# Up-projection: blocks evicted and cast ahead of the weight casts; one identity matrix for all stages of a hybrid decoder layer

## The chip, the cores and the metric

The kernel runs on the eight cores of one Trainium2 chip, one launch for the whole step. Its time is the device time, in microseconds (us), of the slowest core. A core has five engines that run side by side and meet at semaphores: TensorE (PE in the rows, its weight loads PEld), VectorE (DVE), ScalarE (ACT), GpSimd (POOL) and SyncE (SP, which issues most transfers).

## The reference, cut to what matters

One inference step of a decoder layer with d_model 1024: 2048 prompt tokens and eight sample sequences of eight tokens. Each core computes 256 prompt tokens and one sample sequence, so 264 columns (`MINE`) pass through the dense layers.

```python
h = rmsnorm(x, g_pre_mix)
qa, ka, va, oa, ig, lf, qb, kb, vb, qc, kc, vc = project(h, w_in, b_igate, b_fgate)
h_a, y_b, y_c, state = mixer(qa, ka, va, ig, lf, qb, kb, vb, qc, kc, vc, b_sb)
x = x + rmsnorm(merge(h_a, oa, y_b, y_c, g_mlstm, w_out, x.dtype), g_post_mix)
u = jax.nn.relu(jnp.einsum('btd,df->btf', rmsnorm(x, g_pre_mlp), w_up))
x = x + rmsnorm(jnp.einsum('btf,fd->btd', jnp.square(u), w_down), g_post_mlp)
```

The mixer has three parts: an mLSTM (4 heads), a dilated window attention (6 heads) and a stick-breaking attention (6 heads).

## The kernel before, in words

The program is a row of six stages, one Python function each, with a barrier of all engines between them: `project_phase` (lines 145 to 920: norm, the combined input projection, keys and values to scratch in HBM), `mlstm_prompt_phase` (923), `stick_prompt_phase` (1264), `dilated_prompt_phase` (1482), `sample_phase` (1803) and `mlp_phase` (from 2393: output projection, up-projection, down-projection). In each stage every engine has a program of its own, written out by hand in one order; an engine runs it in that order and stops at each `wait_ge` until the semaphore has the count.

**The MLP stage.** All products are made of a high and a low part in fp32r: three matmuls for each pair, high x high, high x low, low x high (`product`, lines 2616 to 2619). So each weight block, 128 x 2048 numbers or 1 MB, passes through four steps: SyncE loads it into a slot `WR` (line 2464), ScalarE rounds it into `WH` (`high`, 2504), VectorE subtracts to get `WL` (`low`, 2560, in place over `WR`), TensorE multiplies. There are `RW` = 5 slots; the load of block b waits until TensorE has done with block b - 5. The blocks are numbered: 4 of the output projection (`OUTS`), then 16 of the up-projection (`UPS`), then 16 of the down-projection. Below, up-block b means block `OUTS` + b.

The up-projection has KF = 32 outputs f of 128 features; up-block b holds outputs 2b and 2b + 1 (`GRP` = 2). An output takes 8 x 3 matmuls of 264 columns into one of 6 PSUM banks (`RING`), so a block is 48 matmuls. Output f goes through four small instructions:

- VectorE takes relu and the norm's factor out of the bank into one of three buffers `RT` (line 2600), which frees the bank;
- GpSimd squares it in place (line 2495);
- ScalarE rounds it into `UH` (`hidden`, line 2521);
- VectorE subtracts into `UL` (`hidden_low`, line 2590).

TensorE may begin the first output of up-block b + 3 when output 2b has left its bank (`left`, n - 6) and when `WL` of up-block b + 3 is there. Up-blocks 0 and 1 are computed together before the norm's factor is known (`grown_together`), up-block 2 follows, and the loop over f starts when that factor `RS` is there (`rs_ok` 2, written by ScalarE at line 2511). In that loop the order is, before the change, with `AHEAD` = 3:

```python
            for f in range(KF):              # ScalarE
                if f % GRP == 0:
                    high(OUTS + f // GRP + AHEAD)
                hidden(f)
            for f in range(KF):              # VectorE
                if f % GRP == 0:
                    low(OUTS + f // GRP + AHEAD)
                done(dve, KD + f)
                if f >= 3:
                    dve.wait_ge(ul_ok, f - 2)
                dve.scalar_tensor_tensor(out=RT[f % 3][:, :], ...)
                if f:
                    hidden_low(f - 1)
```

So at the head of each pair (f = 2b) both engines first take the weights of up-block b + 3. The down-projection follows without a barrier: 8 outputs of 32 x 3 matmuls, whose first output reads `UH` and `UL` of f = 0, 1, ... 31 in that order, and needs the weights of up-numbering 16 (for f below 16) and 17.

**The stage heads.** Each of five stages builds a 128 x 128 identity of its own on GpSimd (a memset and an affine_select), for transposes by TensorE: in mLSTM lines 984 and 989, in stick-breaking 1316 and 1319, in the dilated stage 1531 and 1533, in the sample stage 1960 and 1962. TensorE's program waits for it as its first step in these four. Stick-breaking's GpSimd also builds a causal mask (1317, 1321) and copies both to fp32r (`ident_r`, `mask_r`, lines 1324 and 1325), then zeroes a buffer (1327); its TensorE waits for the copies. In mLSTM GpSimd scales `KX` (993) after its constants and multiplies `OX` (999) later; SyncE's queue carries that stage's loads, the loads of the next stage, and last the stores of the state (lines 978 and 979).

Of the kernel before, what the change touches and what calls it, by code (L numbers as in the profile page):

```python
# [17 lines left out]
F32 = mybir.dt.float32  # L18
F32R = mybir.dt.float32r
# [6 lines left out]
P = 128  # L26
# [118 lines left out]
def project_phase(nc, A, S, O, stored_ok, kept, stick):  # L145
# [12 lines left out]
    with ExitStack() as ctx:  # L158
# [6 lines left out]
        ident = m.sb("ident", [P, P])  # L165
# [757 lines left out]
def mlstm_prompt_phase(nc, A, S, O, Y, stored_ok, ahead, kept):  # L923
# [6 lines left out]
    with ExitStack() as ctx:  # L930
# [6 lines left out]
        ident, mask = (m.sb(x, [P, P]) for x in ("ident", "mask"))  # L937
# [155 lines left out]
        def _(pe):  # L1093
            pe.wait_ge(consts, 2)
# [86 lines left out]
class StickInputs:  # L1181
# [17 lines left out]
    def keep(self, nc, ctx, after):  # L1199

        assert after.late_first == self.first, (after.late_first, self.first)
        sb = lambda name, shape: ctx.enter_context(nc.sbuf_tensor(name, shape, F32))
        sb("pc_places", [P, (self.end - nc.sbuf_base) // 4])
        assert nc.sbuf_base == self.end
        self.UC, self.bsb = sb("ma_UC", [P, HA, P]), sb("pc_bsb", [P, HC])
# [58 lines left out]
def stick_prompt_phase(nc, A, S, O, Y, stored_ok, ins_, ahead):  # L1264
# [20 lines left out]
    with ExitStack() as ctx:  # L1285
# [8 lines left out]
        ident, mask = m.sb("ident", [P, P]), m.sb("mask", [P, P])  # L1294
        ident_r, mask_r = (m.sb(x, [P, P], F32R) for x in ("ident_r", "mask_r"))
# [5 lines left out]
        consts, nb_ok, edge_ok, pads_ok = (m.sem(x) for x in ("consts", "nb_ok", "edge_ok", "pads_ok"))  # L1301
# [13 lines left out]
        def _(pool):  # L1315
            pool.memset(ident[:, :], 0.0)
            pool.memset(mask[:, :], 0.0).then_inc(consts, 1)
            pool.wait_ge(consts, 1)
            pool.affine_select(out=ident[:, :], in_=ident[:, :], compare_op=ALU.not_equal, fill=1.0, base=0,
                               pattern=[[-1, P]], channel_multiplier=1)  # L1320
            pool.affine_select(out=mask[:, :], in_=mask[:, :], compare_op=ALU.is_gt, fill=NEG, base=0,
                               pattern=[[-1, P]], channel_multiplier=1).then_inc(consts, 1)
            pool.wait_ge(consts, 2)
# [107 lines left out]
        def _(pe):  # L1431
            pe.wait_ge(consts, 3)
# [59 lines left out]
def dilated_prompt_phase(nc, A, S, O, Y, ins_, ahead):  # L1492
# [12 lines left out]
    with ExitStack() as ctx:  # L1505
# [10 lines left out]
        ident = m.sb("ident", [P, P])  # L1516
# [4 lines left out]
        consts = m.sem("consts")  # L1521
# [7 lines left out]
        @block.gpsimd  # L1529
        def _(pool):  # L1530
            pool.memset(ident[:, :], 0.0).then_inc(consts, 1)
            pool.wait_ge(consts, 1)
            pool.affine_select(out=ident[:, :], in_=ident[:, :], compare_op=ALU.not_equal, fill=1.0, base=0,
                               pattern=[[-1, P]], channel_multiplier=1).then_inc(consts, 1)
# [83 lines left out]
        def _(pe):  # L1618
# [60 lines left out]
            pe.wait_ge(consts, 2)  # L1679
# [123 lines left out]
def sample_phase(nc, A, S, O, Y, stored_ok, ins_, ahead):  # L1803
# [10 lines left out]
    with ExitStack() as ctx:  # L1814
# [12 lines left out]
        ident, ones = m.sb("ident", [P, P]), m.sb("ones", [P, P])  # L1827
# [49 lines left out]
        built, pads, q_in, ident_ok = (m.sem(x) for x in ("built", "pads", "q_in", "ident_ok"))  # L1877
# [81 lines left out]
        def _(pool):  # L1959
            pool.memset(ident[:, :], 0.0).then_inc(ident_ok, 1)  # L1960
            pool.wait_ge(ident_ok, 1)
            pool.affine_select(out=ident[:, :], in_=ident[:, :], compare_op=ALU.not_equal, fill=1.0, base=0, pattern=[[-1, P]], channel_multiplier=1).then_inc(ident_ok, 1)
# [270 lines left out]
        def _(pe):  # L2233
            pe.wait_ge(ident_ok, 2)
# [158 lines left out]
def mlp_phase(nc, A, S, O, Y, stored_ok, ins_):  # L2393
# [8 lines left out]
    with ExitStack() as ctx:  # L2402
# [97 lines left out]
        def _(act):  # L2500
# [54 lines left out]
        def _(dve):  # L2555
# [38 lines left out]
            for f in range(KF):  # L2594
                if f % GRP == 0:
                    low(OUTS + f // GRP + AHEAD)
# [4 lines left out]
                if f:  # L2601
                    hidden_low(f - 1)
            hidden_low(KF - 1)
# [91 lines left out]
def build(nc, A, O):  # L2695
# [11 lines left out]
    with ExitStack() as ctx:  # L2707
        Y = ctx.enter_context(nc.sbuf_tensor("mixed", [P, KD, MINE], F32))
        kept = Carried(nc, nc.sbuf_base - 4 * KD * MINE)
        stick = StickInputs(nc, nc.sbuf_base + DilatedInputs.EARLY)  # L2710
        project_phase(nc, A, S, O, stored_ok, kept, stick)

        sample, mlp = SampleInputs(nc), MlpInputs(nc)
        with ExitStack() as dilated_ctx:
            dilated = DilatedInputs(nc, dilated_ctx)
            with ExitStack() as stick_ctx:
                stick.keep(nc, stick_ctx, dilated)
                mlstm_prompt_phase(nc, A, S, O, Y, stored_ok, stick, kept)
                stick_prompt_phase(nc, A, S, O, Y, stored_ok, stick, dilated)
            dilated_prompt_phase(nc, A, S, O, Y, dilated, sample)  # L2720
        sample_phase(nc, A, S, O, Y, stored_ok, sample, mlp)
# [94 lines left out]
```

## Time and profile before

| what | value |
|---|---|
| three runs of the kernel before, us | 962.92, 965.40, 966.65 (median 965.40) |
| the profiled execution, its own time | 960.83 us |
| its span on the slowest core, core 1 | 958.8 us |
| spans of the eight cores | 943.8 to 958.8 us |
| mean granted TensorE clock of core 1 | 0.945 |
| TensorE busy in the span | 863.1 us (90%) |
| VectorE, ScalarE, GpSimd busy | 423.1, 368.9, 183.7 us |

Times in rows are microseconds from the span's start, on core 1. Busy time of TensorE is modelled, since matmuls overlap; what a matmul costs in a stream is the distance between two starts. The granted clock is 1.00 at 2.4 GHz and 0.50 at 1.2 GHz. A row's square bracket gives the idle time of its engine just before it and what ended that.

### The profile page before, as it was taken

The page shows a single profiled execution, that of the slowest core. Times are in us where ns is not written, and L with a number is a line of the kernel's source. Part 1 is how long each engine was busy: PE and PEld are TensorE (multiplying, and loading weights), DVE is VectorE, ACT ScalarE, POOL GpSimd, SP SyncE. Part 2 cuts the span into 40 slices and gives each one's busy share as a digit, 9 for nine tenths or more (in the row PEclk, how much of TensorE's full clock was granted, in tenths as well). Part 3 has the DMA queues.
Part 4 walks back from the last instruction along what each step waited for, and adds up shares of the span by engine and source line. Part 5 has one row for each costly group of instructions (what it writes and reads, how often), then busy time and mean ns, then how long its engine had stood idle before and what let it go on. Part 6 is the DMA issues. An engine that isn't in the chain of part 4 may idle for free. (4 is left out here: it accounts for less than half of the span.)

```text
span 958.8 us, 15479 instructions; the slowest of 8 cores (943.8 to 958.8 us)
## 1 busy us (share of the span) xinstructions
PE 863.1 (90%) x6265; PEld 806.8 (84%) x6265; DVE 423.1 (44%) x741; ACT 368.9 (38%) x614; POOL 183.7 (19%) x230
## 2 busy tenths in 40 slices
PE   5999999999999998999549998977687899989995
PEld 4999889998789998999438997865477899989995
DVE  4433133202532002205368985666753755666322
ACT  6663221311213112215248772444654444335321
POOL 2883000000000000000145661020313222220000
PEclk7999999999999999899669999988998899999998
DMA  8632434624456136428699903729537244444521
GB/s 211 196 95 98 120 92 121 190 83 118 93 124 198 69 94 212 111 54 277 157 265 236 232 4 71 223 77 345 187 103 251 88 176 175 153 157 163 189 89 46
DMA packets 84030, 142.49 MB, mean 149 GB/s; under 512 B 30518, under 2 KB 69528, under 8 KB 75256
## 3 DMA queue, kind: packets, MB, share of 16 engines
q1 hardware_dynamic: 73608, 117.61, 42.6%
q0 software_dynamic: 1616, 16.25, 4.9%
q10 hardware_dynamic: 8736, 7.65, 2.7%
q8 instruction: 50, 0.82, 0.3%
q14 instruction: 20, 0.16, 0.1%
HBM read 112.25 MB, written 35.50 MB: 154 GB/s over the span
## 5 line engine op out<-in xcount | busy, mean ns | idle before, releaser
L865 PE MATMUL pj_PP<-pj_WH,pj_XHf 128*128 128x384 f32 (+2 forms) x448 | 143.7, 321 | 11.3 <-DVE pj_XLf L642 11.2
L866 PE MATMUL pj_PP<-pj_WL,pj_XHf 128*128 128x384 f32 (+2 forms) x448 | 141.1, 315 | 0.0
L867 PE MATMUL pj_PP<-pj_WH,pj_XLf 128*128 128x384 f32 (+2 forms) x448 | 140.9, 314 | 0.0
L2560 DVE TENSOR_TENSOR ml_WL<-ml_WR,ml_WH 128x2048 fp32r<-128x2048 f32 x35 | 80.6, 2307 | 86.5 <-ACT ml_WH L2504 86.5
L2617 PE MATMUL ml_PP<-ml_IH,ml_WH 128*128 128x264 f32 x320 | 94.0, 294 | 10.0 <-DVE ml_IL L2585 3.7
L865 PEld LDWEIGHTS pj_PP<-pj_WH,pj_XHf 128*128 128x128 f32 x448 | 86.9, 194 | 14.2 <-DVE pj_WL L635 9.5
L2618 PE MATMUL ml_PP<-ml_IL,ml_WH 128*128 128x264 f32 x320 | 92.3, 288 | 0.0
L2619 PE MATMUL ml_PP<-ml_IH,ml_WL 128*128 128x264 f32 x320 | 92.2, 288 | 0.0
L635 DVE SCALAR_TENSOR_TENSOR pj_WL<-pj_WR,pj_g_pre,pj_WH 128x384 fp32r<-128x384 f32 (+2 forms) x72 | 36.5, 572 | 117.1 <-ACT pj_WH L515 109.9
L866 PEld LDWEIGHTS pj_PP<-pj_WL,pj_XHf 128*128 128x128 f32 x448 | 87.1, 195 | 0.0
L867 PEld LDWEIGHTS pj_PP<-pj_WH,pj_XLf 128*128 128x128 f32 x448 | 86.9, 194 | 0.0
L2617 PE MATMUL ml_PP<-ml_UH,ml_WH 128*128 128x264 f32 x256 | 73.8, 288 | 3.0 <-DVE ml_UL L2590 2.8
L2504 ACT ACTIVATE ml_WH<-ml_WR 128x2048 fp32r<-128x2048 f32 x34 | 64.7, 1907 | 23.3 <-DMA ml_WR<-in_w_down 9.8
L2618 PE MATMUL ml_PP<-ml_UL,ml_WH 128*128 128x264 f32 x256 | 73.2, 286 | 0.0
L2617 PEld LDWEIGHTS ml_PP<-ml_IH,ml_WH 128*128 128x128 f32 x320 | 62.0, 194 | 13.2 <-issue 8.0
L2619 PE MATMUL ml_PP<-ml_UH,ml_WL 128*128 128x264 f32 x256 | 73.1, 286 | 0.0
L803 PE MATMUL pj_PP<-pj_XHf,pj_WH 128*128 128x512 f32 (+1 forms) x192 | 70.3, 366 | 0.0
L805 PE MATMUL pj_PP<-pj_XHf,pj_WL 128*128 128x512 f32 (+1 forms) x192 | 69.7, 363 | 0.0
L804 PE MATMUL pj_PP<-pj_XLf,pj_WH 128*128 128x512 f32 (+1 forms) x192 | 69.7, 363 | 0.0
L589 ACT ACTIVATE pj_KH<-pj_KS 128x512 fp32r<-128x512 f32 (+1 forms) x36 | 20.4, 566 | 118.7 <-DVE pj_KS L676 96.8
L563 ACT ACTIVATE pj_VS<-pj_PP,pj_rs 128x384 f32<-128x384 f32 (+2 forms) x54 | 28.1, 542 | 95.5 <-PE pj_PP L867 64.5
L2618 PEld LDWEIGHTS ml_PP<-ml_IL,ml_WH 128*128 128x128 f32 x320 | 62.0, 194 | 0.0
(444 smaller groups left out, 1955.9 us busy)
## 6 DMA issues: line engine op xcount, KB each, us to landing
ml_WR<-in_w_up SPq DMA_DIRECT2D x16, 1024.0 KB, 5.4
ml_WR<-in_w_down SPq DMA_DIRECT2D x16, 1024.0 KB, 4.8
pj_XRf<-in_x_turned ACTq DMA_DIRECT2D x6, 1024.0 KB, 8.7
pb_K<-scratch_kX SPq DMA_DIRECT2D x12, 512.0 KB, 9.1
scratch_kX<-pj_KH SPq DMA_DIRECT2D x18, 256.0 KB, 3.3
scratch_kX<-pj_KL SPq DMA_DIRECT2D x18, 256.0 KB, 4.2
pc_K<-scratch_kX SPq DMA_DIRECT2D x8, 512.0 KB, 18.5
ml_WR<-in_w_out SPq DMA_DIRECT2D x4, 1024.0 KB, 9.2
```

The source lines that it names most:

```text
L635: dve.scalar_tensor_tensor(out=part(WL, s, k, 0, n), in0=part(WR, s, k, 0, n), scalar=g_pre[:, k:k + 1], in1=part(WH, s, k, 0, n).bitcast( ...
L803: pe.matmul(out, hi, tokens(XH, k, a, e), start=(k == 0), stop=False)
L804: pe.matmul(out, hi, tokens(XL, k, a, e), start=False, stop=False)
L805: ins = pe.matmul(out, lo, tokens(XH, k, a, e), start=False, stop=(k == KD - 1))
L865: pe.matmul(out, tokens(XH, *x), hi, start=(k == 0), stop=False)
L866: pe.matmul(out, tokens(XH, *x), lo, start=False, stop=False)
L867: return pe.matmul(out, tokens(XL, *x), hi, start=False, stop=(k == KD - 1))
L2504: act.activation(WH[b % RW][:, :], WR[b % RW][:, :], ACT.Copy).then_inc(wh_ok, 1)
L2560: dve.tensor_tensor(WL[b % RW][:, :], WR[b % RW][:, :], WH[b % RW][:, :].bitcast(F32), ALU.subtract).then_inc(wl_ok, 1)
L2617: pe.matmul(out, hi, xh, start=first, stop=False)
L2618: pe.matmul(out, hi, xl, start=False, stop=False)
L2619: return pe.matmul(out, lo, xh, start=False, stop=last)
```

## The change

In the up-projection ScalarE rounds output 2b first and then the weights of up-block b + 3; VectorE evicts outputs 2b and 2b + 1, makes `UL` of 2b, and subtracts the weights of up-block b + 3 then. One identity is allocated for the whole program and built once, in the projection stage; the other stages read it. Stick-breaking's mask and the two fp32r copies are made by GpSimd in the mLSTM stage, behind the scaling of `KX`.

```diff
 # mlp_phase, ScalarE
             for f in range(KF):
+                hidden(f)
                 if f % GRP == 0:
                     high(OUTS + f // GRP + AHEAD)
-                hidden(f)
 # mlp_phase, VectorE
             for f in range(KF):
-                if f % GRP == 0:
-                    low(OUTS + f // GRP + AHEAD)
                 done(dve, KD + f)
...
                 if f:
                     hidden_low(f - 1)
+                if f % GRP == 1:
+                    low(OUTS + f // GRP + AHEAD)
             hidden_low(KF - 1)
 # build
+        ident = ctx.enter_context(nc.sbuf_tensor("ident", [P, P], F32))
 # mlstm_prompt_phase, GpSimd
             pool.memset(mask[:, :], 0.0)
-            pool.memset(ident[:, :], 0.0)
...
             pool.affine_select(out=mask[:, :], in_=mask[:, :], compare_op=ALU.is_ge, fill=NEG, base=0,
-                               pattern=[[1, P]], channel_multiplier=-1)
-            pool.affine_select(out=ident[:, :], in_=ident[:, :], compare_op=ALU.not_equal, fill=1.0, base=0,
-                               pattern=[[-1, P]], channel_multiplier=1).then_inc(consts, 1)
+                               pattern=[[1, P]], channel_multiplier=-1).then_inc(consts, 1)
             pool.memset(VX[:, :, :, HD:E1], 1.0).then_inc(vx_ok, 1)
             pool.wait_ge(kx_in, 16)
             pool.tensor_tensor(KX[:, :, :, :], KX[:, :, :, :], ks[...], ALU.mult).then_inc(kw_ok, 1)
+            pool.memset(later[:, :], 0.0).then_inc(consts, 1)
+            pool.wait_ge(consts, 3)
+            pool.affine_select(out=later[:, :], in_=later[:, :], compare_op=ALU.is_gt, fill=NEG, base=0,
+                               pattern=[[-1, P]], channel_multiplier=1).then_inc(consts, 1)
+            pool.tensor_copy(ahead.ident_r[:, :], ident[:, :])
+            pool.wait_ge(consts, 4)
+            pool.tensor_copy(ahead.mask_r[:, :], later[:, :])
 # mlstm_prompt_phase, TensorE
-            pe.wait_ge(consts, 2)
 # stick_prompt_phase, GpSimd
-            pool.memset(ident[:, :], 0.0)
-            pool.memset(mask[:, :], 0.0).then_inc(consts, 1)
...
-            pool.tensor_copy(ident_r[:, :], ident[:, :])
-            pool.tensor_copy(mask_r[:, :], mask[:, :]).then_inc(consts, 1)
 # stick_prompt_phase, TensorE
-            pe.wait_ge(consts, 3)
 # dilated_prompt_phase, GpSimd and TensorE
-            pool.memset(ident[:, :], 0.0).then_inc(consts, 1)
...
-            pe.wait_ge(consts, 2)
 # sample_phase, GpSimd and TensorE
-            pool.memset(ident[:, :], 0.0).then_inc(ident_ok, 1)
...
-            pe.wait_ge(ident_ok, 2)
```

## Rows read from the trace of the kernel before

**Rows 1.** The page's groups by line: line, names, count, busy, mean, idle before, releaser.
```profile
L2560 DVE TENSOR_TENSOR ml_WL<-ml_WR,ml_WH 128x2048 fp32r<-128x2048 f32 x35 | 80.6, 2307 | 86.5 <-ACT ml_WH L2504 86.5
```

**Rows 2.** The chain that ended last, one period of the up-projection: start, us, what.
```profile
779.04 0.44 DVE ml_RT L2600
779.55 1.34 POOL ml_RT L2495 x2
780.91 0.42 ACT ml_UH L2521
...
785.38 0.44 DVE ml_RT L2600
```

**Rows 3.** Timeline of the next period: start, us, engine, line, what [idle before].
```profile
785.96 0.36 PE L2617 MATMUL ml_PP<-ml_IH,ml_WH 128*128 128x264 f32 x1 [0.30 <-DVE ml_RT L2600]
...
786.67 0.42 ACT L2521 ACTIVATE ml_UH<-ml_RT 128x264 fp32r<-128x264 f32 x1 [3.52 <-POOL ml_RT L2495]
...
787.25 0.43 ACT L2521 ACTIVATE ml_UH<-ml_RT 128x264 fp32r<-128x264 f32 x1 [0.16 <-POOL ml_RT L2495]
...
787.58 1.90 ACT L2504 ACTIVATE ml_WH<-ml_WR 128x2048 fp32r<-128x2048 f32 x1
...
789.52 2.29 DVE L2560 TENSOR_TENSOR ml_WL<-ml_WR,ml_WH 128x2048 fp32r<-128x2048 f32 x1 [1.96 <-ACT ml_WH L2504]
```

**Rows 4.** Timeline of ScalarE in the down-projection: evictions of two neighbouring outputs.
```profile
889.45 0.39 ACT L2516 ACTIVATE ml_SQ<-ml_PP 128x264 f32<-128x264 f32 x1 [4.85 <-PE ml_PP L2619]
...
901.05 0.39 ACT L2516 ACTIVATE ml_SQ<-ml_PP 128x264 f32<-128x264 f32 x1 [4.87 <-PE ml_PP L2619]
```

**Rows 5.** Timelines by engine at the head of the loop over f.
```profile
761.81 0.42 ACT L2511 ACTIVATE ml_RS<-ml_RS 128x264 f32<-128x264 f32 x1
...
764.14 2.29 DVE L2560 TENSOR_TENSOR ml_WL<-ml_WR,ml_WH 128x2048 fp32r<-128x2048 f32 x1 [4.69 <-ACT ml_WH L2504]
766.47 0.77 DVE L2600 SCALAR_TENSOR_TENSOR ml_RT<-ml_PP,ml_RS 128x264 f32<-128x264 f32 x2
...
767.05 0.36 PE L2617 MATMUL ml_PP<-ml_IH,ml_WH 128*128 128x264 f32 x1
```

**Rows 6.** Timeline of TensorE from the down-projection's first matmul to its end.
```profile
849.28 0.39 PE L2617 MATMUL ml_PP<-ml_UH,ml_WH 128*128 128x264 f32 x1 [0.20 <-DVE ml_RT L2600]
...
862.31 0.39 PE L2617 MATMUL ml_PP<-ml_UH,ml_WH 128*128 128x264 f32 x1 [2.05 <-DVE ml_UL L2590]
...
863.71 0.59 PE L2617 MATMUL ml_PP<-ml_UH,ml_WH 128*128 128x264 f32 x1 [0.77 <-DVE ml_UL L2590]
...
947.25 1.13 PE L2657 MATMUL ml_NP<-ml_SQ,ml_ones 128*128 128x264 f32 x3
```

**Rows 7.** Windows: stretch, length, busy time of each engine, granted clock, DMA share, GB/s.
```profile
864.00:866.00 2.00, 2.00 (x10) 2.00 (x10) 0.63 (x2) 2.00 (x2) 0.00 (x0) 0.50 0.03 8
```

**Rows 8.** Timelines by engine at the heads of stick-breaking and of the dilated stage.
```profile
491.76 0.20 POOL L1316 MEMSET pc_ident<- 128x128 f32 x1 [4.69 <-POOLq L112]
...
493.44 0.69 PE L1177 MATMUL pc_ZP<-pc_K,pc_QH 128*128 128x384 f32 x1 [5.62 <-POOL pc_mask_r L1325]
...
496.22 0.95 DVE L1405 TENSOR_TENSOR_SCAN pc_PR<-pc_R,pc_BY 128x384 f32<-128x384 f32 x1 [1.91 <-ACT pc_R L1361]
...
590.33 0.20 POOL L1531 MEMSET pb_ident<- 128x128 f32 x1 [12.14 <-POOLq L112]
...
591.03 0.69 PE L1631 MATMUL pb_ZN<-pb_K,pb_QH 128*128 128x384 f32 x1 [2.15 <-POOL pb_ident L1533]
```

**Rows 9.** Timelines by engine in mLSTM and at the head of the sample stage.
```profile
475.68 1.41 POOL L999 TENSOR_TENSOR ma_OX<-ma_OX,ma_gm 128x256 f32<-128x256 f32 x2 [6.24 <-DMA ma_gm<-in_g_mlstm]
...
489.88 0.62 SPq L979 DMA_DIRECT2D out_p_n<-ma_UC  x1
...
640.85 0.18 DVE L2088 SCALAR_TENSOR_TENSOR sa_lf<-sa_f,sa_nf 8x4 f32<-8x4 f32 x1 [0.22 <-ACT sa_nf L2003]
```

**Rows 10.** The page's DMA issues: what, count, KB each, median us to landing.
```profile
ml_WR<-in_w_up SPq DMA_DIRECT2D x16, 1024.0 KB, 5.4
```

More of the change, by code:

```diff
@@ L142, in __init__, with project_phase @@
         self.tri = at("tri", [P, P], 1928)
-def project_phase(nc, A, S, O, stored_ok, kept, stick):
+def project_phase(nc, ident, A, S, O, stored_ok, kept, stick):
     CH = 512
@@ L164, in project_phase @@
         SS = m.sb("SS", [P, KD, DT])
-        ident = m.sb("ident", [P, P])
         ones = m.sb("ones", [P, P])
@@ L920, in _, with mlstm_prompt_phase @@
                             update(u - start_of[s] - 1)
-def mlstm_prompt_phase(nc, A, S, O, Y, stored_ok, ahead, kept):
+def mlstm_prompt_phase(nc, ident, A, S, O, Y, stored_ok, ahead, kept):
     with ExitStack() as ctx:
@@ L936, in mlstm_prompt_phase @@
         gm = m.sb("gm", [P, HA, HD])
-        ident, mask = (m.sb(x, [P, P]) for x in ("ident", "mask"))
+        mask, later = (m.sb(x, [P, P]) for x in ("mask", "later"))
         eps = m.sb("eps", [P, 1])
@@ L1204, in keep @@
         assert nc.sbuf_base == self.end
+        self.ident_r, self.mask_r = (ctx.enter_context(nc.sbuf_tensor(f"pc_{x}", [P, P], F32R)) for x in ("ident_r", "mask_r"))
         self.UC, self.bsb = sb("ma_UC", [P, HA, P]), sb("pc_bsb", [P, HC])
@@ L1261, in far_values, with stick_prompt_phase @@
             sp.dma_start(self.VF[g][:, c, :, :], rows).then_inc(self.vf_in[g], 16)
-def stick_prompt_phase(nc, A, S, O, Y, stored_ok, ins_, ahead):
+def stick_prompt_phase(nc, ident, A, S, O, Y, stored_ok, ins_, ahead):
     CH, NCH = 512, SEQ // 512
@@ L1293, in stick_prompt_phase @@
         YS = m.sb("YS", [P, PAIRS, OT, P])
-        ident, mask = m.sb("ident", [P, P]), m.sb("mask", [P, P])
-        ident_r, mask_r = (m.sb(x, [P, P], F32R) for x in ("ident_r", "mask_r"))
+        ident_r, mask_r = ins_.ident_r, ins_.mask_r
         bsb, nbsb = ins_.bsb, m.sb("nbsb", [P, HC])
@@ L1300, in stick_prompt_phase @@
         BY = m.ps("BY", [P, CH])
-        consts, nb_ok, edge_ok, pads_ok = (m.sem(x) for x in ("consts", "nb_ok", "edge_ok", "pads_ok"))
+        nb_ok, edge_ok, pads_ok = (m.sem(x) for x in ("nb_ok", "edge_ok", "pads_ok"))
         b_in = ins_.b_in
@@ L1315, in _ @@
         def _(pool):
-            pool.memset(ident[:, :], 0.0)
-            pool.memset(mask[:, :], 0.0).then_inc(consts, 1)
[L1318 to L1323, printed above, removed]
-            pool.tensor_copy(ident_r[:, :], ident[:, :])
-            pool.tensor_copy(mask_r[:, :], mask[:, :]).then_inc(consts, 1)
             pool.memset(PR[NCH % 2][:, :, :, :], 0.0).then_inc(pads_ok, 1)
@@ L1489, in _, with dilated_prompt_phase @@
                 ins.then_inc(o_ok, 1)
-def dilated_prompt_phase(nc, A, S, O, Y, ins_, ahead):
+def dilated_prompt_phase(nc, ident, A, S, O, Y, ins_, ahead):
     CH = 512
@@ L1515, in dilated_prompt_phase @@
         YS = m.sb("YS", [P, PAIRS, 2, P])
-        ident = m.sb("ident", [P, P])
         ZF = [m.ps(f"ZF{i}", [P, CH]) for i in range(NZ)]
@@ L1520, in dilated_prompt_phase @@
         YP = [m.ps(f"YP{i}", [P, CH]) for i in range(2)]
-        consts = m.sem("consts")
         k_in = [ins_.k0_in, ins_.k1_in, m.sem("k_in2")]
@@ L1530, in _ @@
         def _(pool):
-            pool.memset(ident[:, :], 0.0).then_inc(consts, 1)
-            pool.wait_ge(consts, 1)
-            pool.affine_select(out=ident[:, :], in_=ident[:, :], compare_op=ALU.not_equal, fill=1.0, base=0,
-                               pattern=[[-1, P]], channel_multiplier=1).then_inc(consts, 1)
             pool.wait_ge(far_ok, N // PAIRS)
@@ L1800, in low, with sample_phase @@
         return dve.tensor_tensor(self.WL[b][:, :], self.WR[b][:, :], self.WH[b][:, :].bitcast(F32), ALU.subtract)
-def sample_phase(nc, A, S, O, Y, stored_ok, ins_, ahead):
+def sample_phase(nc, ident, A, S, O, Y, stored_ok, ins_, ahead):
     HT_, HW = 2 * DT, 32
@@ L1826, in sample_phase @@
         VX = m.sb("VX", [DT, HA, E1])
-        ident, ones = m.sb("ident", [P, P]), m.sb("ones", [P, P])
+        ones = m.sb("ones", [P, P])
         tri, last, maska = (m.sb(x, [DT, DT]) for x in ("tri", "last", "maska"))
@@ L1875, in sample_phase @@
         ZP = m.ps("ZP", [P, 3 * 512])
-        built, pads, q_in, ident_ok = (m.sem(x) for x in ("built", "pads", "q_in", "ident_ok"))
+        built, pads, q_in = (m.sem(x) for x in ("built", "pads", "q_in"))
         pk_in = [m.sem(f"pk_in{G}") for G in range(GROUPS - 1)] + [ins_.newest_in]
@@ L1959, in _ @@
         def _(pool):
-            pool.memset(ident[:, :], 0.0).then_inc(ident_ok, 1)
-            pool.wait_ge(ident_ok, 1)
-            pool.affine_select(out=ident[:, :], in_=ident[:, :], compare_op=ALU.not_equal, fill=1.0, base=0, pattern=[[-1, P]], channel_multiplier=1).then_inc(ident_ok, 1)
             for x, v in ((ones, 1.0), (tri, 1.0), (last, 1.0), (maska, 0.0), (eps, EPS), (BY, 0.0)):
@@ L2710, in build @@
         stick = StickInputs(nc, nc.sbuf_base + DilatedInputs.EARLY)
-        project_phase(nc, A, S, O, stored_ok, kept, stick)
+        project_phase(nc, ident, A, S, O, stored_ok, kept, stick)
         sample, mlp = SampleInputs(nc), MlpInputs(nc)
@@ L2717, in build @@
                 stick.keep(nc, stick_ctx, dilated)
[L2718 to L2721, printed above, removed]
+                mlstm_prompt_phase(nc, ident, A, S, O, Y, stored_ok, stick, kept)
+                stick_prompt_phase(nc, ident, A, S, O, Y, stored_ok, stick, dilated)
+            dilated_prompt_phase(nc, ident, A, S, O, Y, dilated, sample)
+        sample_phase(nc, ident, A, S, O, Y, stored_ok, sample, mlp)
         mlp_phase(nc, A, S, O, Y, stored_ok, mlp)
```

## The prediction

> **What bounds the kernel now.** I read the page's groups first. The reader is to see that VectorE's subtraction of weight blocks sits idle for 86.5 us in front of ScalarE's rounding [rows 1]; in a kernel whose TensorE is busy nine tenths of the time, this is the one large wait that looks like a ring between two engines. Next I read the chain of waits. Through the up-projection it hardly touches TensorE. It goes round: eviction of output 2b, two squarings on GpSimd, the rounding of output 2b + 1, the rounding of a weight block, its subtraction, and the next eviction, one turn from 779.04 to 785.38, that is 6.34 us [rows 2]. What TensorE itself needs for a turn comes from the down-projection, where it never waits: 96 matmuls in 901.05 - 889.45 = 11.60 us [rows 4], so 0.1208 us each and 5.80 us for the 48 of an up-block. TensorE loses 0.54 us in each block, and the timeline shows where: it stands 0.30 us idle by the modelled ends, released by the eviction of output 2b [rows 3], which had to wait for the weights. The bound of this stage is the ring, not the array.
>
> The windows and the timelines then show the rest. Behind the last up-block TensorE waits for the last `UL`, 2.05 and 0.77 us [rows 6], and after that the granted clock is 0.50, the lower level of 1.2 GHz [rows 7]. At the heads of stick-breaking and of the dilated stage TensorE's first matmul is released by GpSimd's constants [rows 8].
>
> **The ring after the change.** Measured from the start of output 2b's eviction (785.38), the rounding of 2b starts 786.67 - 785.38 = 1.29 later, that of 2b + 1 787.25 - 785.38 = 1.87 later [rows 2, 3]. The weight rounding follows 0.33 behind the rounding ahead of it (787.58 - 787.25), the subtraction 1.94 behind that, and the next eviction 6.34 - 1.87 - 0.33 - 1.94 = 2.20 behind that. The change puts the weights behind the rounding of 2b instead of 2b + 1, so the turn becomes 1.29 + 0.33 + 1.94 + 2.20 = 5.76 us. No instruction is added or removed: VectorE, ScalarE and GpSimd do the same work for each pair. 5.76 is just under TensorE's 5.80, so TensorE becomes the bound, with next to nothing to spare.
>
> What is queued behind the new waits: on ScalarE the rounding of 2b + 1 now stands behind 1.90 us of weight rounding, so `UL` of 2b + 1 comes late, but its buffer is wanted again only three outputs on. On VectorE the eviction of 2b + 2 stands behind the subtraction, and TensorE has that bank filled a block earlier. What is late next is `WL` of up-block b + 3 itself: it ends last now, where the eviction did. No transfer is moved by hand; SyncE's loads wait for TensorE's blocks and come earlier with it.
>
> **The head of the loop costs something.** Before, block 3's weights are subtracted at 764.14 and TensorE starts block 3 at 767.05 [rows 5]. Now output 0 goes first. The factor is there at 761.81 + 0.42 = 762.23; I take 762.4 for the eviction (an estimate, allowing about 0.2 for the signal). Then 1.29 + 0.33 + 1.94 = 3.56 to the subtraction, 765.96, plus 2.29 is 768.25, plus 0.15 (785.38 + 0.44 to 785.96 in [rows 2, 3]) is 768.40 for TensorE. Block 3 starts 1.35 us later than now.
>
> **The thirteen blocks 3 to 15.** Before: 849.28 - 767.05 = 82.23 us [rows 5, 6]. After: 13 x 5.80 = 75.40, so the down-projection starts at 768.40 + 75.40 = 843.80 instead of 849.28: 5.48 us gained.
>
> **The tail.** Before, the down-projection takes 947.25 - 849.28 = 97.97 us [rows 6], against 768 x 0.1208 = 92.80: 5.17 lost to the two waits, the restarts and the half clock. After, the subtractions are 5.76 apart from 765.96, so those of numbering 17 and 18 start at 846.60 and 852.36, and the second ends at 854.65 with `UL` of output 31 right behind it, ready about 855.0 + 0.15. TensorE reaches output 31 at 843.80 + 31 x 3 x 0.1208 = 855.03. I put 0.2 us of wait there, so 4.97 of the 5.17 go. MLP together: 5.48 + 4.97 = 10.45 us. The lower bound for this term: if TensorE stops briefly at every block because the ring has jitter, say 0.17 a block (as much as the signal's 0.15 and a little, an estimate), it is 2.2 less, 8.2.
>
> **The stage heads.** Stick-breaking's GpSimd starts at 491.76 and TensorE is released at 493.44 [rows 8]. Without the constants TensorE can start about 0.1 after the stage, so 1.55 us earlier; its operands were loaded in the stage before. VectorE's first scan waited 1.91 idle for ScalarE, which waited for TensorE, so VectorE has room for the whole 1.55, by 0.36. The stage behind is a pipeline of its engines, so I carry all of it to the end: 1.55, between 0.3 (if zeroing the buffer on both engines at once holds the scan up) and 1.6. In the dilated stage: 591.03 - 590.33 less 0.1 = 0.6, between 0 and 0.65. In the sample stage the chain at the head goes through ScalarE into VectorE's 640.85 [rows 9], not through the identity; GpSimd's gathers are issued some 0.6 earlier, and I book 0, with 0.6 as the upper end. In mLSTM I book 0 for both signs: the stage ends on SyncE's last store at 489.88 [rows 9], whose queue is unchanged. The constants moved there are part of the 1.68 us (491.76 to 493.44) that they took in stick-breaking, and they hide in GpSimd's 6.24 us of waiting ahead of 475.68 [rows 9]; without that cover they would cost at most the 1.68.
>
> **The sum.** 10.45 + 1.55 + 0.6 = 12.6 us. Against the profiled execution's own 960.83 us that gives 948.2. The median of the runs shown, 965.40, is 4.6 above that execution, and the runs lie from 962.92 to 966.65; the time asked for is of their kind, so 965.4 - 12.6 = 952.8 us. All cores run the same program, so I expect the slowest to gain what this one does.
>
> **Rivals.**
>
> *The clock falls at block 3.* The 1.35 us that TensorE newly waits at 767 could bring the low clock. For it: after the waits of 2.05 and 0.77 us it fell [rows 6, 7]. Against it: those were two close together, this is one between dense blocks, and the stop of 0.5 us in every block did not bring it. Price: the loss of 5.17 less the idle time of 2.05 + 0.77 and the restarts of about 0.7 is some 1.7 us; 0.2 comes back since the last `UL` is then in time. 965.4 - 11.1 = 954.3. The Trainium skill (TensorE: Matmul & The Clock Gate, "HAM oscillation — how this bites in real kernels") warns that a wait between bursts of matmuls can send the array back to half its clock, and that each such wait pays for it anew; by that rule this rival would be the likelier one.
>
> *The heads give nothing.* Another wait, a buffer or a load, ends as late as the constants did. For it: VectorE has only 0.36 us to spare in stick-breaking. Against it: TensorE is the releaser down that line in the rows. 965.4 - 10.45 = 955.0.
>
> *The ring stays the bound.* The change would not do what it says: some signal or the late rounding of 2b + 1 keeps the turn at 6.34. Then the down-projection starts at 768.40 + 13 x 6.34 = 850.8, 1.5 later than now; the tail still saves 4.97 and the heads 2.15. 965.4 - 5.6 = 959.8.
>
> *Slower: the weight loads become the bound.* One load of 1 MB takes 5.4 us to land [rows 10], and TensorE will want one every 5.80 us, on eight cores at once. If they landed only every 7.2 us, thirteen blocks would cost 13 x 1.4 = 18.2 more than forecast: 971.0. It starts to cost above 5.80 us a load and eats the whole gain at 5.80 + 12.6 / 13 = 6.77. Against it: five slots let loads overlap, and TensorE runs the down-projection at this pace now without a wait.
>
> **How the numbers follow.** Forecast 0.62; clock 0.13; heads 0.13; ring 0.07; loads 0.02; anything else 0.03. The measurement can tell 0.5%, or 4.8 us, from no change. Faster by more: the first three, 0.88, half of the ring's case, which lies near the border, and part of the rest, 0.92; same 0.06; slower 0.02. The range reaches from 949.5, where the sample stage gives its 0.6 and the runs fall as far below the median as the lowest shown (2.5), to 957.5, where the MLP gives its lower bound and the heads 0.3, with 0.6 for the spread of the runs; it leaves the ring's case and the slower one outside.
>
> **What would show it.** The evictions at line 2600 come in pairs 5.8 us apart, not 6.34; the rounding of weights starts behind the first output of a pair; TensorE's first matmul of a block, where it waits at all, is released by `WL` (line 2560). Block 3 starts about 1.35 us later after the factor `RS`, and the clock there stays at 1.00. Between the down-projection's first matmul and its end there are about 93 us, not 98, with no window at 0.50. Stick-breaking's first matmul comes within 0.2 us of the stage's start, and the stage is 1.5 us shorter. I am wrong if the pairs stay 6 us apart or more, if TensorE waits for weights in every block, or if the stages behind the earlier heads keep their length.

## The result, and the profile after

The kernel after takes 947.8 us as the median of 5 runs (946.85 to 955.34), the kernel before in the same comparison 964.42 (958.57 to 966.65). The ratio is 0.986, with a 95% interval of 0.9824 to 0.9896: faster by 1.4%. The forecast was 952.8 against a median of 965.4, a ratio of 0.987. Set against the forecast's own 965.4 the measured ratio makes 951.9 us, inside the range of 949.5 to 957.5; the bare median of 947.8 lies 1.7 us under it. Some executions of either kernel are longer, with a lower granted clock on the cores of one die or both, and the ratios here leave them out.

The profile after was taken on core 4, span 953.2 us; its own time was 955.34. Lines have moved: the eviction `RT` is line 2576 now, the square 2473, `UH` 2499, `WH` 2482, `WL` 2538, `UL` 2568, the matmuls 2595 to 2597, their sums 2635.

The page's groups, as in [rows 1]; with them the two groups of TensorE's first matmul of three, up-projection (and output projection) and down-projection:

```profile
L2538 DVE TENSOR_TENSOR ml_WL<-ml_WR,ml_WH 128x2048 fp32r<-128x2048 f32 x35 | 80.6, 2307 | 74.6 <-ACT ml_WH L2482 74.6
...
L2595 PE MATMUL ml_PP<-ml_IH,ml_WH 128*128 128x264 f32 x320 | 92.8, 290 | 7.6 <-DVE ml_IL L2563 3.7
...
L2595 PE MATMUL ml_PP<-ml_UH,ml_WH 128*128 128x264 f32 x256 | 72.7, 284 | 0.0
```

VectorE still stands 74.6 us idle in front of `WH`, only 11.9 less than before: that idle time was a place to look, not the amount to be won. What is gone is TensorE's share in it. The down-projection's matmuls have no idle time at all. TensorE's waits in the MLP stage (engine, line, releaser: us, times, longest):

```profile
PE ml_NP L2635 <- POOL ml_SQ L2465: 6.6, 1, 6.6
PE ml_PP L2595 <- DVE ml_IL L2563: 3.7, 1, 3.7
PE ml_PP L2595 <- DVE ml_IL L2547: 2.9, 1, 2.9
PE ml_PP L2595 <- DVE ml_WL L2538: 1.0, 1, 1.0
```

One wait for weights is left, 1.0 us, at up-block 3. The first three lie ahead of the loop and were there before (5.2, 3.7 and 3.0 us). The 13 waits for an eviction (3.6 us in all) and the two for `UL` (2.8) are gone. The chain that ended last shows where the 1.0 comes from, from the norm's factor to the first matmul of block 3 (start, us, what), to be read against [rows 5]:

```profile
766.88 0.43 ACT ml_RS L2489
767.33 0.45 DVE ml_RT L2576
767.85 0.64 POOL ml_RT L2473
768.51 0.42 ACT ml_UH L2499
768.93 1.82 ACT ml_WH L2482
770.77 2.30 DVE ml_WL L2538
773.12 0.39 PE ml_PP L2595
```

The first eviction starts at once behind the factor, where it used to wait for a block's weights, and block 3's weights come after it. From the factor's end (766.88 + 0.42 = 767.30) to block 3 are 5.82 us, before 767.05 - 762.23 = 4.82. A turn of the ring, timeline as in [rows 3]:

```profile
785.78 0.42 ACT L2499 ACTIVATE ml_UH<-ml_RT 128x264 fp32r<-128x264 f32 x1 [3.22 <-POOL ml_RT L2473]
...
786.11 1.90 ACT L2482 ACTIVATE ml_WH<-ml_WR 128x2048 fp32r<-128x2048 f32 x1
...
788.04 2.29 DVE L2538 TENSOR_TENSOR ml_WL<-ml_WR,ml_WH 128x2048 fp32r<-128x2048 f32 x1 [1.37 <-ACT ml_WH L2482]
...
790.25 0.42 DVE L2576 SCALAR_TENSOR_TENSOR ml_RT<-ml_PP,ml_RS 128x264 f32<-128x264 f32 x1
...
791.53 0.42 ACT L2499 ACTIVATE ml_UH<-ml_RT 128x264 fp32r<-128x264 f32 x1 [3.21 <-POOL ml_RT L2473]
...
791.87 1.90 ACT L2482 ACTIVATE ml_WH<-ml_WR 128x2048 fp32r<-128x2048 f32 x1
```

From one weight rounding to the next are 791.87 - 786.11 = 5.76 us, 6.34 before. Ten turns further on the subtraction that stands at 788.04 here starts at 845.61: 5.757 a turn. TensorE goes into the down-projection without a stop, and the clock holds (windows, columns as in [rows 7]; the first is the head of the loop with the 1.0 us wait):

```profile
764.00:784.00 20.00, 19.01 (x154) 18.67 (x154) 11.63 (x15) 8.53 (x11) 3.87 (x6) 1.00 0.62 205
848.00:868.00 20.00, 20.00 (x167) 19.98 (x166) 14.36 (x14) 12.80 (x12) 2.66 (x4) 1.00 0.47 160
868.00:943.00 75.00, 74.81 (x614) 73.97 (x612) 22.92 (x10) 22.39 (x25) 4.54 (x6) 1.00 0.37 127
```

At the heads of stick-breaking and of the dilated stage (timelines, as in [rows 8]) no constant is built, and the first matmul of each is released by TensorE's own sequencer (PEq), no longer by GpSimd:

```profile
496.47 1.81 POOL L1318 MEMSET pc_PR<- 128x2052 f32 x1 [3.78 <-POOLq L112]
...
496.66 0.66 PE L1179 MATMUL pc_ZP<-pc_K,pc_QH 128*128 128x384 f32 x1 [3.23 <-PEq L112]
...
594.46 0.41 PE L1614 MATMUL pb_ZN<-pb_K,pb_QH 128*128 128x384 f32 x1 [1.63 <-PEq L112]
```

The stage lengths of all kernels stand in one table, since the MLP's loop is the same on every core to some hundredths while whole spans differ by some 20 us. They are differences of starts in the timelines, medians of the eight cores in us. Loop: first eviction to the down-projection's first matmul. Down: from there to the last norm factor's first instruction. Mixed stages: from one stage's first instruction to the next one's.

```
kernel               stick   dilated  loop    down
before               98.51   48.88    82.81   99.42
after                96.63   48.10    81.30   94.26
order_only           98.04   49.87    81.30   94.25
constants_only       97.03   48.27    82.81   99.32
weights_behind_pair  97.03   48.37    88.86   96.05
two_products         96.98   48.17    80.67  105.58
two_products_opened  97.00   48.19    60.68   94.28
vector_only          97.01   48.35    80.32   94.19
early_and_vector     96.93   48.29    80.03   94.19
after_again          96.83   48.27    81.30   94.25
vector_only_timed    96.34   48.34    80.32   94.19
stick_late           97.92   48.21    81.30   94.26
dilated_late         96.27   48.74    81.30   94.26
```

To the loop belongs what lies ahead of it: from the factor's end to the first eviction it was 766.47 - 762.23 = 4.24 us before and is 0.03 now. So the MLP gained (4.24 + 82.81 + 99.42) - (0.03 + 81.30 + 94.26) = 10.88 us, stick-breaking 1.88, the dilated stage 0.78, together 13.5, which is 1.4% of 964.42. The medians of the runs differ by 16.6; what that has above the stages is not explained by them, and runs of the kernel after lie up to 8.5 us apart.

### The profile page after: what moved, and what is told of

It reads as the page before. It is cut to its first block and busy times, and to the rows that moved or that the text cites. A ratio compares the mean times of both kernels' runs of the same rounds, so it can differ in the third digit from the quotient of the medians.

```text
span 953.2 us, 15466 instructions; the slowest of 8 cores (929.0 to 953.2 us)
## 1 busy us (share of the span) xinstructions
PE 861.1 (90%) x6265; PEld 806.6 (85%) x6265; DVE 422.7 (44%) x741; ACT 367.0 (39%) x614; POOL 181.8 (19%) x222
## 5 line engine op out<-in xcount | busy, mean ns | idle before, releaser
L2538 DVE TENSOR_TENSOR ml_WL<-ml_WR,ml_WH 128x2048 fp32r<-128x2048 f32 x35 | 80.6, 2307 | 74.6 <-ACT ml_WH L2482 74.6
```

Of the source, the lines that this page charges most:

```text
L2538: dve.tensor_tensor(WL[b % RW][:, :], WR[b % RW][:, :], WH[b % RW][:, :].bitcast(F32), ALU.subtract).then_inc(wl_ok, 1)
```

## The experiments

The theory: before, the first output's eviction, both squares, the second output's rounding and the two weight passes of 1.90 and 2.29 us stood in series in each turn; the change takes the second output's square and rounding out of that series, which is enough to bring the ring under TensorE's 5.80. The heads of two stages give the rest. The main rivals: the heads give all or nothing, only VectorE's half of the order matters, or the ring was opened by far more than TensorE shows.

**The order alone.** The kernel before, with the changed order in the MLP:

```diff
             for f in range(KF):              # ScalarE
+                hidden(f)
                 if f % GRP == 0:
                     high(OUTS + f // GRP + AHEAD)
-                hidden(f)
             for f in range(KF):              # VectorE
-                if f % GRP == 0:
-                    low(OUTS + f // GRP + AHEAD)
...
+                if f % GRP == 1:
+                    low(OUTS + f // GRP + AHEAD)
```

> The kernel before with the order of ScalarE and VectorE in the MLP changed alone; the constants are built in every stage as before. Theory (two parts that add up): the order is worth what its stages lost in the profile after, 5.7 us from the norm factor to the down-projection's start (87.05 to 81.3) and 5.2 us in the down-projection (99.42 to 94.26 as the median of the cores), together 10.9 us, a ratio to the kernel before of about 0.989; stick-breaking stays at 98.5 us and the dilated stage at 48.9. Rival (the time comes from the heads of the stages, and the MLP only waits elsewhere): ratio 0.997 or nearer to 1, with the loop at 82.8 us or the down-projection at 99.4.

Measured: ratio 0.9883 (0.9838 to 0.9928); loop 81.30 and down-projection 94.25, as in the kernel after. Stick-breaking 98.04 and the dilated stage 49.87, as before. The rival falls.

**The constants alone.** The kernel after, with the diff above taken back.

> The changed kernel with the MLP's order as before: only the one identity matrix and the early mask remain. Theory: stick-breaking loses 1.55 to 1.9 us (98.5 to about 96.6) and the dilated stage 0.6 to 0.8 (48.9 to about 48.1), 2.2 to 2.7 us, a ratio of 0.997 to 0.998; the loop stays at 82.8 us with 6.34 a turn and the down-projection at 99.4. Rival 1 (what a head gains is lost where the cores next wait for data): ratio 1.000. Rival 2 (the early start in the attention stages also brings the MLP's weights earlier, and the stages' gain is larger than their heads): ratio under 0.995.

Measured: ratio 0.9953 (0.9919 to 0.9988); loop 82.81, down-projection 99.32, stick-breaking 97.03, dilated stage 48.27. The stages say theory; the ratio alone could not tell 0.9975 from rival 2's border. The two parts multiply to 0.9883 x 0.9953 = 0.984, and the whole gave 0.986: within the intervals they add up.

**The weights behind the whole pair.** One condition of the kernel after is changed:

```diff
             for f in range(KF):              # ScalarE
                 hidden(f)
-                if f % GRP == 0:
+                if f % GRP == 1:
                     high(OUTS + f // GRP + AHEAD)
```

> The changed kernel, with ScalarE's rounding of the weights one step later: behind the rounding of the pair's odd output instead of between the two. VectorE's order is that of the changed kernel. Theory (a ring of four engines, in which the weight rounding and the weight rest must not both lie in series with the even output's way): the rounding of 1.90 us comes into the ring again, a turn is 6.34 us as in the kernel before, the loop takes 82 to 83 us from the first eviction and TensorE waits at every block for the weights' rest; with the waits at the start of the down-projection nearly all of the MLP's 10.9 us is lost, ratio to the kernel before 0.995 to 0.998. Rival (it is VectorE's order alone that counts, evictions ahead of the weights' rest): the turn stays 5.76 to 5.80 us and the time that of the changed kernel, 0.986.

Measured: ratio 0.9951 (0.9891 to 1.0011). The turn is 6.34 us (timeline of VectorE, two neighbouring subtractions):

```profile
772.73 2.29 DVE L2538 TENSOR_TENSOR ml_WL<-ml_WR,ml_WH 128x2048 fp32r<-128x2048 f32 x1 [1.96 <-ACT ml_WH L2482]
779.07 2.29 DVE L2538 TENSOR_TENSOR ml_WL<-ml_WR,ml_WH 128x2048 fp32r<-128x2048 f32 x1 [1.95 <-ACT ml_WH L2482]
```

VectorE waits 1.96 us for `WH` again, as in [rows 3], not 1.37, and TensorE waits for `WL` 14 times, 5.1 us in all. So VectorE's order alone is not enough: with ScalarE's rounding of weights behind the second output the ring is back. My figure for the loop, 82 to 83, was wrong (88.86 measured): the 13 turns of 6.34 run from block 3, and block 3 starts 6.4 us behind the factor (768.73 against 761.90 + 0.42), which I had left out. With the 0.03 ahead of it, factor to end is 88.89 + 96.05 = 184.9 us, against 186.5 before and 175.6 after: 9.4 of the 10.9 are lost.

**Two products.** To see the ring without TensorE, the third matmul of three (`WL` times `IH`) is left out in up-blocks 2 to 15 (`both` is `b < OUTS`), with `stop` on the second:

```diff
-                pe.matmul(out, hi, xl, start=False, stop=False)
-                return pe.matmul(out, lo, xh, start=False, stop=last)
+                if not both:
+                    return pe.matmul(out, hi, xl, start=False, stop=last)
...
```

> The changed kernel without the product of the weights' rest and the rounded activations in the up-projection's blocks 2 to 15 (two matmuls in place of three for each k; the weights' rest is still computed and waited for). TensorE's work of a block then takes two thirds of 5.80, some 3.87 us, so that the turn shows the ring of the four engines alone. Theory: in the changed kernel TensorE sets the turn (5.80 us) and the ring could run a little faster or just as fast: read from the head of the loop, where no block of TensorE's holds it, weights' rest 2.29, eviction 0.34, square 0.6, rounding 0.42, weight rounding 1.90 and the hops add up to 5.6 to 5.8 us; so the turn hardly falls, 5.5 to 5.8 us, and TensorE waits 1.7 to 1.9 us a block for the weights' rest: the change took the ring only to where TensorE takes over. Rival (the ring has been opened, the weight casts run beside it): the turn falls to 3.9 to 4.5 us.

Measured on core 6, timelines of VectorE and of TensorE:

```profile
786.69 2.29 DVE L2538 TENSOR_TENSOR ml_WL<-ml_WR,ml_WH 128x2048 fp32r<-128x2048 f32 x1 [1.37 <-ACT ml_WH L2482]
792.45 2.29 DVE L2538 TENSOR_TENSOR ml_WL<-ml_WR,ml_WH 128x2048 fp32r<-128x2048 f32 x1 [1.38 <-ACT ml_WH L2482]
```

```profile
789.03 0.39 PE L2595 MATMUL ml_PP<-ml_IH,ml_WH 128*128 128x264 f32 x1 [1.57 <-DVE ml_WL L2538]
794.79 0.39 PE L2595 MATMUL ml_PP<-ml_IH,ml_WH 128*128 128x264 f32 x1 [1.58 <-DVE ml_WL L2538]
```

A third of TensorE's work is gone and the turn is 5.76 us all the same, with TensorE standing 1.57 us idle in each block, a little less than the 1.7 to 1.9 expected. The ring after the change needs 5.76 by itself; it lies just under TensorE's 5.80, as the forecast had it, and no more. The rival falls. The loop of this kernel, 80.67, tells the same; its down-projection of 105.58 is another matter (last section).

**Two products, the ring opened.** As above, with ScalarE's order of the kernel before and VectorE's of the kernel after:

```diff
             for f in range(KF):              # ScalarE
-                hidden(f)
                 if f % GRP == 0:
                     high(OUTS + f // GRP + AHEAD)
+                hidden(f)
```

> As the run with two products (the product of the weights' rest and the rounded activations is left out in up-blocks 2 to 15), but with ScalarE's order of the kernel before: the weights' rounding ahead of the pair's even output; VectorE's order stays that of the changed kernel. Theory: with two products the turn was 5.755 us although TensorE's work of a block is 3.87, so the ring by itself takes 5.755, and what closes it is the weights' rounding of 1.90 us in series behind the even output's rounding. Taken ahead of the pair it leaves the series eviction 0.34, square 0.9 with its hops, rounding 0.4, rest of the even output 0.35, weights' rest 2.29: a turn of 4.0 to 4.6 us, VectorE's rest of the weights right behind its own work with no idle time for ScalarE's weights. Rival (the five engines' hops and the two outputs of a pair set 5.76, not the place of the weights' rounding): the turn stays at 5.5 to 5.8.

Measured on core 4, timeline of VectorE:

```profile
784.58 2.28 DVE L2538 TENSOR_TENSOR ml_WL<-ml_WR,ml_WH 128x2048 fp32r<-128x2048 f32 x1
788.87 2.28 DVE L2538 TENSOR_TENSOR ml_WL<-ml_WR,ml_WH 128x2048 fp32r<-128x2048 f32 x1
```

The turn is 4.29 us, the loop 60.68, and the idle time in front of `WH` is gone. The weight rounding is what closed the ring: taken ahead of the pair, it runs on ScalarE while VectorE subtracts the block before.

**VectorE's order alone, all three products.** The same edit of ScalarE's order, on the kernel after.

> The changed kernel with ScalarE's order as before (weights' rounding ahead of the pair); only VectorE's order is changed. Theory: TensorE sets the pace (5.80 us a block) and the ring has over a microsecond in hand; block 3's weights' rest starts 0.7 to 0.8 us earlier after the norm factor, as ScalarE rounds them right behind the factor, so TensorE's one wait falls from 0.99 to 0.2 or 0.3 us, and the loop from 81.3 to 80.5; the down-projection stays 94.3. Of ScalarE's half of the change nothing is needed then. Rival 1 (both engines' orders are needed, as one waits for the other): the turn goes back to 6.34 and the loop to 88 or 89 us. Rival 2 (the weights' rounding ahead of the pair delays the even output, which TensorE then wants at the bank): loop longer than 81.3, TensorE waits at the evictions.

Measured: no wait of TensorE for weights, not even at block 3; loop 80.32, down-projection 94.19. VectorE now waits for TensorE (timeline, core 7):

```profile
804.84 0.43 DVE L2576 SCALAR_TENSOR_TENSOR ml_RT<-ml_PP,ml_RS 128x264 f32<-128x264 f32 x1 [1.71 <-PE ml_PP L2597]
```

The subtractions settle at TensorE's pace, 5.80 us a turn:

```profile
793.93 2.71 DVE L2538 TENSOR_TENSOR ml_WL<-ml_WR,ml_WH 128x2048 fp32r<-128x2048 f32 x1
799.73 2.71 DVE L2538 TENSOR_TENSOR ml_WL<-ml_WR,ml_WH 128x2048 fp32r<-128x2048 f32 x1
```

Against the 4.29 of the run before, the ring has 5.80 - 4.29 = 1.51 us of room. Block 3's subtraction starts 761.58 - 759.08 = 2.50 us behind the factor instead of 3.47, so the whole wait went, where I had expected 0.2 or 0.3 of it to stay. ScalarE's half of the change is not needed, and costs 1.0 us. So VectorE's new order gives a loop of 80.3 with the weights first on ScalarE, 81.3 with them between the two outputs, and 88.9 with them behind both. ScalarE's half alone was not tried: its weight rounding would wait for an eviction that VectorE, in its old order, makes only behind that block's subtraction, which waits for the rounding.

**The same, timed.**

> The changed kernel with ScalarE's order as before (only VectorE's order and the constants are changed), timed. Theory: as in the look at it, loop 80.3 us and down-projection 94.2, 1.0 us under the changed kernel; ratio to the kernel before 0.983 to 0.986, not to be told from the changed kernel's by the medians (0.1 percent), but by the stage lengths. Rival (the order that ran ahead in one look falls back to a turn of 6.34 when loads land later): loop over 81.3 on some core, ratio over 0.99.

Measured: loop 80.30 to 80.33 and down-projection 94.19 or 94.20 on all cores; ratio 0.988 (0.9831 to 0.9928). The stage lengths hold the theory and the rival falls; the ratio, a little above the forecast, cannot tell it from the kernel after.

**And block 3's weights ahead of the factor.** On top of it, `high` and `low` of up-block 3 move ahead of the wait for the norm's factor, and the loop starts with up-block 4 (in VectorE's loop the condition becomes `f % GRP == 1 and f > 1`):

```diff
             high(OUTS + FIRST // GRP)
+            high(OUTS + FIRST // GRP + 1)
             root(1)
...
-                if f % GRP == 0:
+                if f % GRP == 0 and f > 0:
                     high(OUTS + f // GRP + AHEAD)
...
             low(OUTS + FIRST // GRP)
+            low(OUTS + FIRST // GRP + 1)
             dve.wait_ge(rs_ok, 2)
```

> The changed kernel with ScalarE's order as before and, besides, block 3's weights rounded and their rest taken while both engines wait for the norm factor (ScalarE idle 3.48 and VectorE 2.13 us there in the profile after). Theory: TensorE's one wait of 0.99 us at block 3 goes, whatever the first eviction loses (at most 0.3 us, the rest of the weights ends 0.2 behind the factor); loop 81.3 to about 80.3, down-projection 94.3 as before, so 1.0 us under the changed kernel, a ratio to the kernel before of 0.985, which stage lengths can show and the medians cannot. Rival (TensorE then waits elsewhere, for the banks of the first outputs, since they are evicted later than it reaches block 3's): loop 81.0 to 81.5.

Measured: loop 80.03, of which the first eviction gives back up to 0.09 (768.53 against 768.01 + 0.43); no wait at block 3. It is the shortest MLP stage of all, some 0.2 us under the version above. Ratio 0.9876 (0.9824 to 0.9928), beside the kernel after on the same chip:

> The changed kernel as it is, beside the version above on one chip. Theory and rivals alike: ratio to the kernel before 0.986, loop 81.3 us, down-projection 94.3.

Measured: ratio 0.9839 (0.9795 to 0.9883), loop 81.30, down-projection 94.25. So neither version is shown to beat the kernel after in time: 1.0 to 1.3 us of some 950 lies inside both intervals, and the stages that wait for data and for the other cores scatter by more.

**The heads one by one.** Stick-breaking's constants are built at its head again, into the shared buffers, and TensorE waits for them:

```diff
+            pool.memset(late[0][:, :], 0.0)
+            pool.memset(late[1][:, :], 0.0).then_inc(consts, 1)
...
+            pool.tensor_copy(mask_r[:, :], late[1][:, :]).then_inc(consts, 1)
...
+            pe.wait_ge(consts, 3)
```

> The changed kernel, except that stick-breaking's GpSimd builds the two rounded constants at the stage's head again and TensorE waits for them there (the dilated and the sample stage keep the shared identity). Theory (TensorE's first matmul sets the stage's length): TensorE starts 1.5 to 1.7 us after the stage's GpSimd again, and the stage takes 98.0 to 98.6 us as the median of the cores where the changed kernel has 96.6 to 97.0; the dilated stage keeps its 48.1 to 48.3. Rival (the stage got shorter by something else, the shared buffers or the mask's early build): stage 96.6 to 97.2.

Measured: stage 97.92 as the median, just under the range given and outside the rival's 96.6 to 97.2; the dilated stage keeps its 48.21. On core 1 GpSimd starts at 498.34 and the first matmul comes 1.67 us later:

```profile
500.01 0.69 PE L1179 MATMUL pc_ZP<-pc_K,pc_QH 128*128 128x384 f32 x1 [4.62 <-POOL pc_mask_r L1329]
```

The same for the dilated stage (memset, affine_select, a wait of TensorE for 2):

> The changed kernel, except that the dilated stage's GpSimd builds an identity at the stage's head and TensorE waits for it there, as before the change (the transposes still read the shared one). Theory (the head alone): TensorE's idle time ahead of its first matmul is 2.15 us again instead of 1.63, and the cores' stage lengths move up by 0.5 to 0.6, to clusters near 47.3, 48.8 and 49.9. Rival (the 0.8 us came from stick-breaking's end, whose engines now hand over in another order): lengths of 46.8 and 48.2 to 48.4 as in the changed kernel.

Measured on the slowest core, the group of the first matmul:

```profile
L1621 PE MATMUL pb_ZN<-pb_K,pb_QH 128*128 128x384 f32 x12 | 5.7, 477 | 2.1 <-POOL pb_late L1523 2.1
```

The idle time is back from 1.6 to 2.1, and the cores lie at 47.3, 48.6 to 48.9 and 49.8 to 50.0, as the theory had it. With the shared identity, in ten kernels, they lie at 46.7 to 46.8, 48.1 to 48.4 and 49.5 to 49.6. The shift is some 0.5.

## Why the forecast came out, step by step

**What bounds.** The ring bounded the up-projection, and TensorE bounds it after the change. Shown from both sides: lengthening the ring alone brings 6.34 back, and shortening TensorE's work alone leaves 5.76. Where the ring is opened to 4.29, the turn with all three products is TensorE's 5.80.

**The ring's arithmetic.** 5.76 forecast, 5.757 measured, 5.76 without TensorE's hold. The gaps between instructions in the rows of before carried over to an order in which they had not yet stood.

**The head of the loop.** Forecast: block 3 1.35 us later after the factor; measured 5.82 - 4.82 = 1.00. I booked 0.17 for the signal to the first eviction, it was 0.03; eviction to rounding took 1.18 instead of 1.29, since the first one starts with all engines idle (that reason was not tested); and the first matmul came 2.35 behind the subtraction's start, not 2.29 + 0.15.

**Blocks 3 to 15.** 848.62 - 773.12 = 75.50 us; forecast 75.40. From factor to down-projection the gain is 87.05 - 81.32 = 5.73; forecast 5.48.

**The tail.** First matmul to the last sum 941.49 - 848.62 = 92.87 us, forecast 93.0, before 97.97 [rows 6]: 5.10 gained where 4.97 was forecast. The 0.2 us of wait that I put at output 31 shows no row above 0.1.

**The heads.** TensorE starts 0.19 us behind GpSimd in stick-breaking instead of 1.68, so 1.49 earlier; forecast 1.55, where its own 1.68 less 0.1 would be 1.58. The stage gained 1.88 in the two profiles; over all kernels the means are 98.13 us (24 stage lengths, built at the head) and 96.81 (80, built early), 1.32 less, and the shortest 97.50 and 95.96, 1.54 less. The 1.88 was partly scatter. In the dilated stage the idle time fell by 0.52; forecast 0.6. Its mean fell by more, 49.06 to 48.10. Where only this head is late, in dilated_late, the mean is 48.64, 0.54 more than 48.10: that is the idle time. The rest lies in how many cores run the stage's start at the low clock (last section); the forecast had no term for it, and what sets it stays open.

**Booked at nothing.** mLSTM 27.85 and 27.89, the sample stage 71.08 both times. The sample stage differs by several us between cores and runs, so a gain of the 0.6 kept for the upper end could not be seen.

**The clock rival fell, at this size of wait.** The 1.0 us wait at block 3 left the granted clock at 1.00 on every core, and so did the 1.58 us that TensorE waits there with the weights behind the pair. With two products the wait at block 3 is 2.87 us, and there the clock goes to 0.50 on all eight cores; core 6 (timeline of TensorE, then windows as in [rows 7]):

```profile
748.72 0.59 PE L2595 MATMUL ml_PP<-ml_IH,ml_WH 128*128 128x264 f32 x1 [2.87 <-DVE ml_WL L2538]
...
748.72:752.12 3.40, 3.40 (x15) 3.40 (x16) 1.40 (x4) 2.26 (x3) 1.33 (x2) 0.50 0.38 161
...
780.00:832.00 52.00, 39.35 (x307) 37.69 (x307) 33.77 (x45) 23.03 (x28) 12.00 (x18) 1.00 0.48 168
```

With the ring opened besides, the wait is 1.89 us, and seven of eight cores go to 0.50. The 11 waits of some 1.57 us that follow on core 6 with two products, one per block and 17.3 us in all, leave it at 1.00. So what the rival names does happen in this loop, behind longer waits than the 1.35 us forecast. The Trainium skill (TensorE: Matmul & The Clock Gate, "HAM oscillation — how this bites in real kernels") warns of such a fall, and the 2.87 us case agrees; but that section's example has shorter bursts and longer waits than this kernel, so the forecast stretched it when it took the rival for the likelier one by it.

**The other rivals.** The heads did give their part; the ring did open as far as needed; loads land in 6.2 us now, 5.4 before [rows 10], and no matmul waits for one:

```profile
ml_WR<-in_w_up SPq DMA_DIRECT2D x16, 1024.0 KB, 6.2
```

**The sum.** 12.6 us forecast, 10.45 of it in the MLP and 2.15 in the heads. Measured 10.88 in the MLP; the heads 2.66 by the two profiles, 2.3 by the means over all kernels. The sign, the places and the new bound held; the total was low by a twentieth or a little more, though stick-breaking's term, by the means, was too large (1.32 against 1.55). One sum was slightly off: the terms named for the range's lower end, 0.6 and 2.5, give 949.7 and not 949.5.

## What to carry to other kernels

When engines that take turns wait for each other, write down one turn as a series of start-to-start gaps from the timeline, move the instruction on paper, and add up again: that gave 5.76 us to a hundredth. Then compare with the engine behind the ring, as the gain ends where that one takes over (0.54 of the 0.58 us a turn were worth something), and ask which of the moved instructions has to move: here, by the stage lengths, the long pass on ScalarE was best left early. For a change that shares out over stages, compare stage lengths on every core; 1 us in 950 is plain there and invisible in medians of whole runs.

## What the runs showed of the hardware

**A clock between the two levels.** With two products in the loop, six of the eight cores go to a granted clock of 0.81 inside the loop and stay there through the down-projection, where TensorE is busy without a break. Cores 6 and 7, with the same program and the same waits, stay at 1.00 over that time. Windows of core 5:

```profile
860.00:880.00 20.00, 20.00 (x150) 20.00 (x149) 5.16 (x3) 7.05 (x7) 1.52 (x2) 0.81 0.49 168
900.00:920.00 20.00, 20.00 (x150) 20.00 (x149) 6.16 (x3) 7.04 (x7) 1.51 (x2) 0.81 0.33 117
```

On this core it begins between 784 and 786 us (0.83 there), 27 us behind the loop's first eviction; on the six cores between 22 and 51 us. That is neither 1.2 nor 2.4 GHz, and it costs 105.6 - 94.9 = 10.7 us in the down-projection. It was seen in the one profile of this kernel, and what sets it stays open: nothing here ties it to the edit, and the waits alone do not bring it, as cores 6 and 7 show.

**The low clock at a stage's start sorts the cores.** Over the dilated stage, in the ten kernels with the shared identity, cores with less than 1 us at 0.50 take 46.7 to 46.8 us, those with 3.4 to 3.9 us of it 48.1 to 48.4, those with 6.1 to 6.4 us 49.5 to 49.6. With the identity built at the head 11 of 24 stage lengths lay in the slowest group (49.8 to 50.0) and 4 in the fastest (47.3); with the shared one 10 and 18 of 80. These counts might suggest that an earlier first matmul makes the low stretch rarer, but it is not shown: in dilated_late, the one run where only this head is late, 3 of 8 lie in the slowest group and 3 in the fastest.
